# Second expert weights, last gate and final norm issued from ScalarE's queue instead of SyncE's

**Profile.** How to read it: one execution, slowest core, us unless ns; L and a number is a source line. 1 busy time by engine, 2 the same in 40 slices (tenths; PEclk the granted TensorE clock), 3 DMA queues, 4 the chain that set the end, 5 groups by cost and what they waited for, 6 DMA issues and landing times.

```text
span 1187.9 us, 15866 instructions
## 1 busy us (share of the span) xinstructions
PE 1121.3 (94%) x6255; PEld 504.7 (42%) x6255; DVE 322.1 (27%) x727; ACT 217.9 (18%) x394; POOL 45.7 (4%) x97
## 2 busy tenths in 40 slices
PE   8999899999999999998999889899999999999997
PEld 6876675433333433333333333333333333333344
DVE  2362366322222212122121221222222222222233
ACT  3233220221111111111111111111121111111124
POOL 8004200000000000000000000000000000000000
PEclk9999998999999999999999999999999999999999
DMA  9500328989999999999999999999999999999960
GB/s 326 196 1 1 135 100 336 359 353 429 429 428 429 428 429 428 429 428 430 426 430 427 429 428 429 428 429 427 430 428 429 428 428 429 427 429 428 428 282 37
DMA packets 41979, 432.11 MB, mean 364 GB/s; under 512 B 5300, under 2 KB 8696, under 8 KB 16824
## 3 DMA queue, kind: packets, MB, share of 16 engines
q1 hardware_dynamic: 41696, 431.34, 86.7%
q10 hardware_dynamic: 248, 0.29, 0.1%
HBM read 430.57 MB, written 1.05 MB: 363 GB/s over the span
## 4 chain that ended last, share of the span: by engine, by line
PE 57%; DMA 39%; DVE 1%; ACT 1%; issue 1%; POOL 1%; ACTq 0%; SPq 0%; DVEq 0%; POOLq 0%
PE ps L1209 53%; DMA ring<-in_w_dram 38%; PE ps L1752 1%; PE ps L1690 1%; DMA ay<-in_norm_ple_dram 0%; PE ps L1737 0%; PE ps L1624 0%; ACT ring L669 0%; ACTq L543 0%; PE ps L1454 0%; PE ps L1236 0%; PE ps L1608 0%; SPq L314 0%; PE ps L1333 0%; POOL ring L508 0%
## 5 line engine op out<-in xcount | busy, mean ns | idle before, releaser
L1209 PE MATMUL ps<-ring,ay 128*64 128x512 f32 x1024 | 245.4, 623 | 35.9 <-DMA ring<-in_w_dram 34.4
L1209 PE MATMUL ps<-ring,gqk 128*64 128x512 f32 x1024 | 224.3, 596 | 6.2 <-DMA ring<-in_w_dram 5.2
L1121 DVE COPY t<-ps 128x512 f32<-128x512 f32 x32 | 22.1, 691 | 505.7 <-PE ps L1209 505.7
L1209 PEld LDWEIGHTS ps<-ring,ay 128*64 128x64 f32 x1024 | 73.1, 142 | 183.7 <-issue 135.5
L1209 PEld LDWEIGHTS ps<-ring,gqk 128*64 128x64 f32 x1024 | 80.0, 138 | 147.5 <-issue 139.0
L1209 PE MATMUL ps<-ring,bu 128*128 128x512 f32 (+1 forms) x240 | 87.8, 520 | 1.1 <-DVE bu L793 1.0
L726 ACT ACTIVATE t<-ps 128x512 f32<-128x512 f32 x32 | 19.1, 597 | 361.0 <-PE ps L1209 361.0
L1209 PE MATMUL ps<-bu,ring 128*128 128x256 f32 (+2 forms) x328 | 68.9, 370 | 3.2 <-DVE ring L986 1.5
L1209 PEld LDWEIGHTS ps<-bu,ring 128*128 128x128 f32 (+1 forms) x328 | 60.1, 190 | 13.1 <-issue 1.8
L1209 PE MATMUL ps<-yb,ohgt 64*128 64x512 f32 x264 | 65.6, 615 | 0.0
L1209 PEld LDWEIGHTS ps<-ring,bu 128*128 128x128 f32 x240 | 45.5, 195 | 36.9 <-issue 32.7
(11 more groups left out here) (344 smaller groups left out, 826.2 us busy)
## 6 DMA issues: line engine op xcount, KB each, us to landing
ring<-in_w_dram SPq DMA_DIRECT2D x128, 2048.0 KB, 24.6
lg<-in_w_dram SPq DMA_DIRECT2D x16, 2048.0 KB, 25.7
bkv<-in_w_dram SPq DMA_DIRECT2D x16, 2048.0 KB, 30.7
ka<-in_w_dram SPq DMA_DIRECT2D x16, 2048.0 KB, 27.2
bu<-in_w_dram SPq DMA_DIRECT2D x16, 2048.0 KB, 28.6
ring<-in_w_in_dram SPq DMA_DIRECT2D x5, 2048.0 KB, 18.5
ring<-in_w_out_dram SPq DMA_DIRECT2D x1, 4096.0 KB, 13.8
ring<-in_w_ple_gate_dram SPq DMA_DIRECT2D x1, 4096.0 KB, 30.7
```

What stands on the lines that cost most here:

```text
L1121: dve.tensor_copy(HS[:, 512:1024].rearrange("p (j q) -> p j q", j=4), bank(5).rearrange("p (q j) -> p j q", j=4)).then_inc(hs1, 1)
L1209: return pe.matmul(out_, lhs, rhs, start=start, stop=stop, skip_group_check=shared)
```

**Timings so far.**

- median of 3 runs: 1190.81 us (1190.02 to 1194.16)
- profiled execution: 1189.66 us, of which the span from first to last instruction is 1187.9 us
- TensorE busy: 1121.3 us, 94%
- mean data rate: 364 GB/s over the span, 428 to 430 GB/s from 267 to 1128 us
- TensorE's waits for a DMA in the expert loop: 41.6 us in 30 waits

**Reference program.**

```
for e in range(32):                       # tokens that chose e: at most 64 here
    hgl = xb @ w1[e] + b1[e]              # 1024 x 2048
    act = (x_lin + 1.0) * (x_glu * sigmoid(1.702 * x_glu))
    y   = (act @ w2[e] + b2[e]) * gate    # 1024 x 1024
h = h + moe
h = h + sigmoid(rmsnorm(h) @ w_ple_gate) * (p @ w_ple)
return rmsnorm(h, norm_final)
```

**Patch.**

`LEADS`, `w2_done` and `next_w2` go. SP's loop now issues only w1[e+2], four loads in a row behind `w1_used`, for all e from 0 to 29. ScalarE issues the two loads of w2[e+1] right behind its copy of expert e's result, with no wait of their own: the copy already waits for both chunks of w2[e]. Behind w2[31] ScalarE issues the last gate's weights and the final norm's row. The loads ahead of the loop (w1[0], w1[1], w2[0]) stay where they were on SP. No computation, buffer or size is changed.

```diff
-LEADS = ((0, 9, 4), (9, 12, 2), (12, NE // 2 - 1, 0))
...
-                def w2_done(h, c, odd):
-                    sp.wait_ge(w2_used, h * (two * W2C) + (((odd + 1) * nb - 1) * W2C + c + 1))
...
-                def next_w2(h, odd):
-                    for c in range(W2C):
-                        w2_done(h, c, odd)
-                        load_w2(h * 2 + (odd + 1), c)
-
-                for first, last, ahead in LEADS:
-                    with sp.Fori(first, last) as h:
-                        for odd in range(2):
-                            next_w1(h, odd, range(ahead))
-                            next_w2(h, odd)
-                            next_w1(h, odd, range(ahead, W1C))
-                next_w2(NE // 2 - 1, 0)
-                w1_done(NE // 2 - 1, W1C - 1, 0)
+                with sp.Fori(0, NE // 2 - 1) as h:
+                    for odd in range(2):
+                        next_w1(h, odd, range(W1C))
...
-            sp.dma_start(slot(0, 4).rearrange("p (c m) -> p c m", c=W1C),
-                         w_ple_gate[0].rearrange("(c q j) n -> q c (j n)", q=P, j=2)).then_inc(wout_in, 16)
-            sp.dma_start(NF, norm_final.partition_broadcast(P)).then_inc(b1_in, 16)
...
+            def second_weight(e):
+
+                for c in range(W2C):
+                    act.dma_start(W2B[c], w2_v[0, e + 1, c]).then_inc(landed_2[c], 16)
+
+            def last_weights():
+
+                act.dma_start(slot(0, 4).rearrange("p (c m) -> p c m", c=W1C),
+                              w_ple_gate[0].rearrange("(c q j) n -> q c (j n)", q=P, j=2)).then_inc(wout_in, 16)
+                act.dma_start(NF, norm_final.partition_broadcast(P)).then_inc(b1_in, 16)
+
             def experts(nb):
                 with act.Fori(0, NE - 2) as e:
                     for b in range(nb):
                         item(e * nb + b)
+                    second_weight(e)
                 for e in (NE - 2, NE - 1):
                     for b in range(nb):
                         item(e * nb + b, e == NE - 1 and b == nb - 1, e == NE - 2 and b == nb - 1)
+                    if e < NE - 1:
+                        second_weight(e)
+                    if e == NE - 2:
+                        last_weights()
```

**After the run.** The edit cost 0.6% of the run time.

The changed kernel takes **1200.77 us** (median of 13 runs, 1195.83 to 1205.24); the kernel before took 1193.3 us in 13 runs made between them (1190.02 to 1195.7). The ratio is 1.006, with a 95% interval from 1.0044 to 1.0076: **7.2 us slower**. The profiled execution of the changed kernel takes 1197.47 us with a span of 1195.6, which is 7.7 us more than before. The prediction said 8.0 us more, and 1198.8 as the time.

A forecast was written before the change was run, and what follows sets the result against it. The expert loop was taken as bound by data, 29.4 us of loads per expert against TensorE's 26.55. A 7.2 us later c3 of w1[30] plus 0.8 for the clock made 8.0 us, so 1198.8 us, range 1192 to 1209.

The forecast's parts named there:

- The bound: Expert loop: bound by data at 428 GB/s, six loads taking 29.4 us per expert against TensorE's 26.55.
- faster rival: Whole loop: two queues keep DMA engines busier; needs 435 GB/s for 428; about 1181 us at 437; chance 0.09.
- The last weight at 1141.7: End of the load stream: last expert weight lands at 1141.7 for 1139.4, delayed by a 2.3 us gap near 266.
- SP loses two waits and two loads per expert ... this alone is worth nothing: SP's loop: issuing w1[e+2] as soon as w1[e] is read gains nothing for 24 experts.
- Half a share for w2: Both queues full: w1 and w2 get one half of the rate each, so w2's two loads take 19.6 us.
- The rule against it: Skill page: loads from several engines share 16 DMA engines, saving only issue time; read as issuer not mattering, gives 1193.1.
- w2 is never late.: Each expert: w2's loads land 12.4 and 22.2 us after the w1 stage starts, needed at 18.6 and 23.1.
- w2 late: Rival, chance 0.13: w2[30] lands behind all of w1[31], 17.6 us, 1208; or w2's queue is starved, 1227 at share 0.4.
- The wait moves to w1's c3: Each data-bound expert: the 2.85 us wait moves from w2's c0 or w1's c1 to w1's c3.
- 6.9 loads to come, c3 at 1107.9, 7.2 us later: At w1[30]'s c3: 6.9 loads (33.8 us) remain when it lands at 1107.9; TensorE came there at 1100.7 before.
- The clock, 0.8: Behind TensorE's last wait: a low granted clock may cost 0 to 1.6 us, taken as 0.8.
- neutral rival: End of the loop: last bytes alone set TensorE's position, only the 2.3 us gap stays, 1193.1; chance 0.18.

The follow-up runs named there:

- e9: Changed kernel, but SyncE issues w2[29], w2[30], w2[31] ahead of later-needed w1 loads, gate and norm row last; 1.0018, +2.1 us on the kernel before.
- e5: Changed kernel, but ScalarE issues w2[e+1] c0 once w2[e]'s c0 is read, c1 once c1 is; 1.0033, +3.9 us on the kernel before.
- e4: Kernel before, but w1 first in one queue up to expert 17, then two queues as in the changed kernel; 1.0022, +2.6 us.
- e8: Changed kernel unedited, a second profile and more runs beside the kernel before; 1.0067, +8.0 us.
- e1: Kernel before, one queue, but w1[e+2] issued ahead of w2[e+1] for all experts; 1.0129, +15.4 us.
- e2: Kernel before, one queue and its order, but both w2[e+1] loads issued once both chunks of w2[e] are read; 1.0032, +3.8 us.
- e11: Kernel before, but in SyncE's program the branch that runs is put first; 0.9993, -0.8 us.

**Why the prediction was right, and where its steps were off.**

**Right in the whole:** the sum of 8.0 us against 7.2 and 8.0 in two measurements, and the mechanism with it: a gap at the start, and fewer loads to come when w1[30]'s c3 lands. The time itself, 1198.8 against 1200.77, is lower mainly because 1190.81, the median of three runs, was lower than that of 13 (1193.3). Part of the agreement is luck: two terms were off and cancelled within the landing of the last weight, and 0.7 us too much for c3's delay met 0.6 too little for the clock. Point by point:

- *The bound.* The rate is the same with one queue or two, 428.5 GB/s. The faster rival (435 needed) falls with that.
- *The last weight at 1141.7.* It landed at 1141.6, but from two errors that cancel. The dry time was costed at 2.3 us with 3.0 as its end, and it is 3.4 to 3.5. The prediction took SyncE's 244.09 as given in both kernels; in the changed kernel SyncE issues at 242.90, so the four loads of w1[2] are done earlier, while w2's issue stays where it is. By the prediction's own sum the gap is then 267.8 - 264.3 = 3.5. Against that stand 1.6 us of idle time that the kernel before has, and that nobody had costed. What is left is 1.8 us of T - S, and 0.45 us by which the loop starts later in that profile. The step that was off is "SP loses two waits and two loads per expert ... this alone is worth nothing".
- *Half a share for w2.* Yes: two loads issued 0.4 us apart land 9.7 us apart, for 4.9 alone and 9.8 at half the rate, and the 29 pairs ahead of it are within 0.3 us of that. The DMA issues of w2[30], issued at 1093.6 and 1094.0, with the us to landing:

```profile
ring<-in_w_dram ACTq DMA_DIRECT2D x1, 2048.0 KB, 13.7
```

```profile
ring<-in_w_dram ACTq DMA_DIRECT2D x1, 2048.0 KB, 23.0
```

- *The rule against it.* The Trainium skill's page "DMA: Bandwidth & Descriptors", section "Queues, rings and completion order", describes the DMA engines as going round the queues that have work, a packet at a time. The 9.7 us agree with it for pieces of equal size. The Trainium skill's section "Issuing engines are not separate DMA queues" on the same page says that several issuing engines save only the time to issue. The rate agrees with it, for it did not change; the reading that it does not matter who issues does not hold here, since e9 against the changed kernel is 5 to 6 us for moving six w2 loads, the gate and the norm's row from one engine to the other.
- *"w2 is never late."* **Wrong**, and harmless. The two loads take 13.7 and 23.0 us where 11.6 and 21.4 were worked out, so they land 1.6 to 2.1 us later than thought. TensorE waits for w2 19 times, 19.4 us in all, the sign that was to show the rival "w2 late", without that rival's time. In the middle of the loop the data sets the time, so a wait on w2 is one that w1 does not have. e5 takes all of these away and gains no more by that than its gap.
- *The wait moves to w1's c3.* Right for the place at the end, wrong in the pattern. Up to 650 us all waits are on w2. From then on it isn't 2.85 us in each expert: up to 873 us a wait of 4.4 us on c3 comes in one expert of three, with waits of about 1 us on the other two, and behind that c3 has waits of 3.1, 3.1, 2.0 and 3.5 us in four of the experts 25 to 30. Two neighbours in TensorE's timeline, c3 of an odd expert and of the even one after it:

```profile
665.47 3.65 PE L1208 MATMUL ps<-bkv,gqk 128*64 128x512 f32 x16 [0.98 <-DMA bkv<-in_w_dram]
...
696.67 5.35 PE L1208 MATMUL ps<-ring,gqk 128*64 128x512 f32 x16 [4.44 <-DMA ring<-in_w_dram]
```

- *6.9 loads to come, c3 at 1107.9, 7.2 us later.* c3 started at 1107.19 with 7.0 loads to come ((1141.6 - 1107.2) / 4.9), **6.5 us** later. That a long wait fell on expert 30 was chance. In e4 and e5 the last long wait is in front of w1[29]'s c3, and their E - T is 11.4 and 11.8 for 12.1 and 13.1, so little hangs on it.
- *The clock, 0.8.* **1.4** and, in e8, 1.7, against a range of 0 to 1.6. Granted clock 0.62 for the 4 us behind the wait, a mix of 1.2 and 2.4 GHz.
- *The neutral rival* (1193.1, the gap alone): e9 is nearly it, +2.1 us, and it needed the old order at the end. Where TensorE stands at the end does depend on how bytes are shared out.
- *"w2 late"*: its first form is e1, at +15.4 for the 17.6 worked out, and it needs one queue. Its second form, a starved queue, isn't there.

Of the changed kernel's 7.4 to 9.1 us in E - S, 1.8 to 2.4 are the gap less SyncE's gain, and 5.7 to 6.7 the order and the low clock, of which the clock is 1.4 and 1.7. Two expectations of the experiments were off by more: e4's (+2.6 for 5 to 6), for the reason in the second point, and e5's (+3.9 for 6), for the same one: without the gap it keeps SyncE's 1.6 us.

**What to carry to other kernels.**

- The second queue did not add bandwidth to a stream that already filled the DMA engines (428.5 GB/s either way). It gave half of it to what stood there, here w2. Where data bounds the time that is free in the middle and is paid at the end: **count the loads that are still to come when TensorE comes to one and the same product near the end**. At c3 of w1[30] they are 7.9 before ((1139.4 - 1100.7) / 4.9) and 7.0 after; 0.9 loads of 4.9 us are the 4.3 us that the order costs. Here only the last pair of experts needs to be in the order of use.
- A buffer that is loaded in chunks should be asked for chunk by chunk. Tying both requests to the last one was 3.4 us once, where the queues had nothing else, and nothing where they had.
- Cost a move against what its engine does then, too, not only what is moved. The first load of SyncE's loop was 1.2 to 1.6 us late in the kernel before, and every edit tried in that loop took this away unasked.

**What was unexpected of the hardware.**

- **A lightly loaded second queue isn't quick.** A w2 load of 2 MB that shares the engines with a full queue takes 13.7 us; at half rate its bytes take 9.8, and in the quiet stretch of the earlier trace rows a load cost 1.8 us more than its bytes at full rate (its first bytes move about 1 us after the issue, and the rate then builds up). Some 2 us are left that no row explains.
- **A start of SyncE that changes with small edits of its program:** 5.5 and 5.1 us after TensorE's start in the two profiles of the kernel before, 3.9 us in every other kernel, with the branches swapped, with one wait fewer (e2) or with another split of the loop (e1). The mechanism is not shown.
- **The clock behind a wait is not a matter of the wait's length alone.** In the changed kernel a wait of 2.00 us was followed by a slow chunk, one of 3.08 us by a fast one:

```profile
1019.08 3.65 PE L1208 MATMUL ps<-bkv,gqk 128*64 128x512 f32 x16 [3.08 <-DMA bkv<-in_w_dram]
...
1047.85 5.35 PE L1208 MATMUL ps<-ring,gqk 128*64 128x512 f32 x16 [2.00 <-DMA ring<-in_w_dram]
```

What decides between them stays open, and with it 1.4 us of the 7 to 8. The same toss stands in the order of before (13.95 and 15.65 us for w1[30] behind waits of 2.6 us, in the kernel before and e11), so it is not owed to the second queue.
